# A two-layer trunk: RMS norms through token-major sums and a power on GpSimd, and the two heads of a tile in alternating matmuls

**Profiler page.** How to read it: one execution, slowest core, us unless ns; L and a number is a source line. 1 busy time by engine, 2 the same in 40 slices (tenths; PEclk the granted TensorE clock), 3 DMA queues, 4 the chain that set the end, 5 groups by cost and what they waited for, 6 DMA issues and landing times. The chain is left out here.

```text
span 2287.6 us, 27559 instructions
## 1 busy us (share of the span) xinstructions
PE 1681.0 (73%) x9054; PEld 874.2 (38%) x9054; DVE 585.2 (26%) x1316; ACT 450.4 (20%) x738; POOL 192.5 (8%) x354
## 2 busy tenths in 40 slices
PE   3979996865785877777774688954665987777774
PEld 1435444432333433333332344433343543333332
DVE  3133116456324101010101224146534111010112
ACT  2212324234121110101001312332322111101111
POOL 0000005400000000000001000037000000000000
PEclk9988998875797999999997798975577999999997
DMA  7810116840044999999995120110004999999993
GB/s 316 283 74 0 74 40 261 323 187 0 0 184 156 406 407 414 405 411 408 411 412 234 69 104 37 56 55 1 0 37 193 406 416 416 415 415 412 418 418 139
DMA packets 87672, 538.33 MB, mean 235 GB/s; under 512 B 13352, under 2 KB 14632, under 8 KB 27584
## 3 DMA queue, kind: packets, MB, share of 16 engines
q1 hardware_dynamic: 71616, 496.65, 53.5%
q0 software_dynamic: 9008, 28.35, 3.7%
q10 hardware_dynamic: 6992, 12.62, 1.4%
HBM read 511.33 MB, written 26.25 MB: 235 GB/s over the span
## 5 line engine op out<-in xcount | busy, mean ns | idle before, releaser
L540 PE MATMUL bank<-ring,featT 128*64 128x256 f32 (+1 forms) x2560 | 366.1, 431 | 100.6 <-DMA ring<-in_w_expert 71.8
L540 PE MATMUL bank<-featT 128*64 128x512 f32 (+5 forms) x1248 | 264.3, 523 | 73.4 <-DVE featT L1767 23.6
L540 PEld LDWEIGHTS bank<-ring,featT 128*64 128x64 f32 x2560 | 174.3, 138 | 281.8 <-DMA ring<-in_w_expert 130.0
L540 PE MATMUL bank<-hT,ring 128*128 128x512 f32 (+1 forms) x672 | 262.8, 549 | 25.0 <-ACT hT L906 23.2
L1762 DVE TENSOR_TENSOR featT<-featT,bank 128x256 f32<-128x256 f32 x64 | 27.0, 421 | 862.2 <-PE bank L540 862.2
L540 PEld LDWEIGHTS bank<-hT,ring 128*128 128x128 f32 x672 | 130.3, 198 | 146.5 <-issue 126.2
L540 PEld LDWEIGHTS bank<-featT 128*64 128x64 f32 (+2 forms) x1248 | 104.0, 155 | 197.9 <-issue 80.1
L540 PE MATMUL bank<-scratch 64*128 64x128 f32 (+1 forms) x496 | 71.1, 368 | 80.3 <-DVEq L1520 79.8
L540 PE MATMUL bank<-sq,mats 128*128 128x512 f32 (+1 forms) x116 | 59.8, 655 | 64.2 <-SPq L472 28.0
L540 PE MATMUL bank<-ring,hT 128*128 128x384 f32 (+1 forms) x256 | 97.9, 540 | 0.0
L540 PE MATMUL bank<-featT,ring 128*128 128x512 f32 (+1 forms) x256 | 86.6, 501 | 14.6 <-DVEq L1435 13.7
(11 more groups left out here) (224 smaller groups left out, 1752.6 us busy)
## 6 DMA issues: line engine op xcount, KB each, us to landing
ring<-in_w_expert SPq DMA_DIRECT2D x192, 1024.0 KB, 28.2
featT<-in_w_expert SPq DMA_DIRECT2D x96, 1024.0 KB, 28.7
ring<-in_w_mod SPq DMA_DIRECT2D x48, 1024.0 KB, 7.7
vtok<-in_w_expert SPq DMA_DIRECT2D x32, 1024.0 KB, 27.0
Wst<-in_w_expert SPq DMA_DIRECT2D x32, 1024.0 KB, 27.9
scratch<-in_w_expert SPq DMA_DIRECT2D x32, 1024.0 KB, 28.5
ring<-in_w_in SPq DMA_DIRECT2D x28, 1024.0 KB, 7.2
y_rows<-zeros POOLq DMA_DIRECT2D x1, 12288.0 KB, 49.0
```

Source lines behind the costliest of these rows:

```text
L540: return pe.matmul(out, lhsT, rhs, start=start, stop=stop, skip_group_check=True, **kw)
```

**Starting point.**

| | us |
|---|---|
| median of the timed runs (three, 2299.6 to 2300.68) | 2300.47 |
| the profiled execution | 2289.38 |
| its span | 2287.6 |

**Task.**

```python
def rms_norm(x, gain):
    y = x * lax.rsqrt(jnp.mean(x * x, axis=-1, keepdims=True) + 1e-6)
    return y * gain

# one layer
h = modulate(rms_norm(x, norm1), shift, scale)      # adaLN from SiLU(c)
z = h @ w_in                                        # one combined projection, split
# four mixers of 256 features (4 heads of 64): retention, GQA with normed q and k
# and rotary, bidirectional HGRN2 (a gated recurrence), differential attention.
# retention, HGRN2 and differential attention end in rms_norm per head
x = x + gate * (concat(mixers) @ w_out)
h2 = modulate(rms_norm(x, norm2), shift2, scale2)
x = x + gate2 * moe(h2)                             # router, top 2 of 32 experts
# at the end: rms_norm(x, norm_f)
```

**Modification.** Sums of squares come out token-major: 128 columns of `sq` are loaded as the weights, and one column of `ALL_MEAN` (or two of `HEAD_MEAN`, `head_sel`) moves, so a norm's means are a [128 tokens, up to 8] piece of a bank. VectorE adds `EPS` into `mean_sq` (`mean_of`), GpSimd raises it to −0.5 (`inverse_root`), and TensorE spreads the result over the features again (`spread`: `inv_rms` broadcast as weights, the identity moves) into a bank of a new job (`ss1b`, `gsb`, `osb`, `ss2b`, `ssfb`). VectorE's multiplies read that bank. The root on ScalarE, its bias and the reciprocals on VectorE go. In the differential attention the spread and multiply of a norm come one step after its mean. The first layer's `ss1b` stands behind the first modulation unit on TensorE.

Besides, `value_product` and the levels' scores take the two heads in turns, matmul by matmul. A value product waits for the weights of both heads at once; a level begins both banks first and ends both at its end.

The diff, cut to its core:

```diff
         else:
+            jobs += [(L, "osb", x) for x in spreads_beside(L, step)]
             jobs += [(L, "oss", x) for x in norms_beside(L, step)]
...
-                jobs += [(0, "mod", u)] + ([(0, "modT", u - 1)] if u else [])
+                jobs += [(0, "mod", u)] + ([(0, "modT", u - 1)] if u else [(0, "ss1b")])
             jobs.append((0, "modT", MOD_FIRST - 1))
+        else:
+            jobs.append((L, "ss1b"))
         jobs += [(L, *x) for x in PROJ_FIRST]
-        jobs += [(L, "gss", i) for i in range(3)]
+        jobs += [(L, "gss", i) for i in range(3)] + [(L, "gsb", i) for i in range(3)]
         jobs += [(L, "rope", f) for f in ROPED_FIRST]
         for j in range(2):
...
-        jobs += [(L, "oss", x) for x in range(4, len(NORMED))]
+        jobs += [(L, "oss", x) for x in range(4, len(NORMED))] + [(L, "osb", x) for x in range(4, len(NORMED))]
         jobs += [(L, "out", f) for f in range(KD)]
-        jobs.append((L, "ss2"))
+        jobs += [(L, "ss2"), (L, "ss2b")]
         jobs += [(L, "router"), (L, "routerT")]
         for i in range(len(tts)):
...
-        rs2 = sb("rs2", [P, 2, TOK])
-        rs = rs2[:, 0, :]
-        eps = sb("eps", [P, 1])
+        mean_sq = sb("mean_sq", [P, 4, 4, 2])
+        inv_rms = sb("inv_rms", [P, 4, 4, 2])
+        minus_half = sb("minus_half", [P, 4, 2])
...
+        head_sel = mats[:, 1, 0:P:HD]
...
-                        ins = mm(ps[:, lo:TOK], ALL_MEAN, sq[:, k % 2, lo:TOK], k == 0, k == KD - 1)
+                        for t in range(lo // P, 4):
+                            ins = mm(ps[:, t:t + 1], sq[:, k % 2, t * P:(t + 1) * P], ALL_MEAN[:, 0:1],
+                                     k == 0 and t == lo // P, k == KD - 1)
...
+                def head_squares(key, x, lo):
+                    ps = begin(*key)
+                    for t in range(lo // P, 4):
+                        ins = mm(ps[:, 2 * t:2 * t + 2], sq[:, x % 2, t * P:(t + 1) * P], head_sel, t == lo // P, t == 3)
+                    end(ins, key)
+
+                def spread(key, of, heads, lo):
+
+                    assert key == spread_key(of)
+                    ps = begin(*key)
+                    n = norms.index(of)
+                    pe.wait_ge(sem("inv_rms"), n + 1)
+                    for t in range(lo // P, 4):
+                        for h in range(heads):
+                            r = slice(P // heads * h, P // heads * (h + 1))
+                            ins = mm(ps[r, t * P:(t + 1) * P], inv_rms[:, n % 4, t, h:h + 1].to_broadcast([P, P // heads]),
+                                     IDENT, True, True, tile_position=(0, r.start))
+                    end(ins, key)
...
                 for i in range(3):
-                    ps = begin(L, "gss", i)
                     pe.wait_ge(sem("gsq"), L * PER_LAYER["gsq"] + i + 1)
-                    end(mm(ps[:, :], HEAD_MEAN, sq[:, i % 2, :], True, True), (L, "gss", i))
+                    head_squares((L, "gss", i), i, 0)
+                for i in range(3):
+                    spread((L, "gsb", i), (L, "gss", i), 2, 0)
...
-                    for hh in range(2):
-                        pe.wait_ge(sem("W_ready", mixer), L * HEADS + 2 * j + hh + 1)
-                        vh = j if mixer == "gqa" else 2 * j + hh
-                        vc = VCOL[mixer] + HD * vh
-                        for g in segs:
-                            parts = [(0, 0), (1, 1)] if g == 0 else [(4, 0), (5, 1), (2, 2), (3, 3)]
-                            for n, (w, t) in enumerate(parts):
+                    pe.wait_ge(sem("W_ready", mixer), L * HEADS + 2 * j + 2)
+                    for g in segs:
+                        parts = [(0, 0), (1, 1)] if g == 0 else [(4, 0), (5, 1), (2, 2), (3, 3)]
+                        for n, (w, t) in enumerate(parts):
+                            for hh in range(2):
+                                vh = j if mixer == "gqa" else 2 * j + hh
+                                vc = VCOL[mixer] + HD * vh
...
+                            for x in spreads_beside(L, step):
+                                spread((L, "osb", x), (L, "oss", x), 2, lo)
...
+                        heads = []
                         for hh in range(2):
                             r = slice(HD * hh, HD * hh + HD)
-                            Q, K = qk[r, m % 3, 0, :], qk[r, m % 3, 1, :]
-                            ps = begin(L, "hl", j, lev, hh)
-                            if lev < 9:
-                                for t in tts:
-
-                                    tq, tk = (t, t) if lev < 8 else (t ^ 1, t)
-                                    ins = mm(ps[:, t * P:(t + 1) * P], K[:, tk * P:(tk + 1) * P], Q[:, tq * P:(tq + 1) * P],
-                                             True, True)
-                            else:
-
-                                for s in range(2):
-                                    for dr in range(2):
-                                        ins = mm(ps[:, s * SEG:(s + 1) * SEG], K[:, dr * SEG + s * P:dr * SEG + s * P + P],
-                                                 Q[:, dr * SEG:(dr + 1) * SEG], dr == 0, dr == 1)
-                            end(ins, (L, "hl", j, lev, hh))
+                            heads.append((begin(L, "hl", j, lev, hh), qk[r, m % 3, 0, :], qk[r, m % 3, 1, :]))
+                        last = [None, None]
+                        if lev < 9:
+                            for t in tts:
+                                tq, tk = (t, t) if lev < 8 else (t ^ 1, t)
+                                for hh, (ps, Q, K) in enumerate(heads):
+                                    last[hh] = mm(ps[:, t * P:(t + 1) * P], K[:, tk * P:(tk + 1) * P],
+                                                  Q[:, tq * P:(tq + 1) * P], True, True)
+                        else:
+                            for s in range(2):
+                                for dr in range(2):
+                                    for hh, (ps, Q, K) in enumerate(heads):
+                                        last[hh] = mm(ps[:, s * SEG:(s + 1) * SEG], K[:, dr * SEG + s * P:dr * SEG + s * P + P],
+                                                      Q[:, dr * SEG:(dr + 1) * SEG], dr == 0, dr == 1)
+                        for hh in range(2):
+                            end(last[hh], (L, "hl", j, lev, hh))
...
-            def root(key, out, lo, done):
-
-                evac(key, out[:, lo:TOK], bank(key)[:, lo:TOK], ACT.Sqrt, done, bias=eps[:, 0:1])
-
...
-            pool.wait_ge(sem("small_ready"), 1)
             st = Steps(pool, sem("pool_steps"))
             did, settle = st.did, st.settle
+            pool.wait_ge(sem("mean_sq"), 1)
+            did(pool.tensor_tensor(inv_rms[:, 0, :, :], mean_sq[:, 0, :, :], minus_half[:, :, :], ALU.pow), sem("inv_rms"))
+            pool.wait_ge(sem("small_ready"), 1)
...
+            def inverse_root(key):
+
+                n = norms.index(key)
+                if n >= 4:
+                    wait_full(pool, spread_key(norms[n - 4]))
+                pool.wait_ge(sem("mean_sq"), n + 1)
+                did(pool.tensor_tensor(inv_rms[:, n % 4, :, :], mean_sq[:, n % 4, :, :], minus_half[:, :, :], ALU.pow), sem("inv_rms"))
+
             for L in range(LAYERS):
                 d, tts = dram[L], token_tiles(L)
+                if L:
+                    inverse_root((L, "ss1"))
+                for i in range(3):
+                    inverse_root((L, "gss", i))
...
                 for j in range(2):
                     for lev in range(1, LEVELS_ALL):
                         level_arguments(j, lev)
+                for x in range(len(NORMED)):
+                    inverse_root((L, "oss", x))
+                inverse_root((L, "ss2"))
...
-            def inverse_root(n, lo):
-
-                dve.wait_ge(sem("root"), n + 1)
-                did(dve.reciprocal(rs[:, lo:TOK], rs[:, lo:TOK]))
-                settle()
-
-            def normalized(n, lo, ready, per_layer):
-
+            def mean_of(key, heads, lo):
+
+                n = norms.index(key)
+                wait_full(dve, key)
+                if n >= 4:
+                    dve.wait_ge(sem("inv_rms"), n - 3)
+                src = bank(key)[:, heads * (lo // P):heads * 4].rearrange("p (t h) -> p t h", h=heads)
+                did(dve.tensor_scalar(mean_sq[:, n % 4, lo // P:4, 0:heads], src, EPS, None, ALU.add))
+                release(key)
...
                 for i in range(3):
-                    dve.wait_ge(sem("groot"), L * PER_LAYER["groot"] + i + 1)
-                    root_i = rs2[:, i % 2, :]
-                    did(dve.reciprocal(root_i, root_i))
-                    settle()
+                    mean_of((L, "gss", i), 2, 0)
+                for i in range(3):
+                    key = (L, "gsb", i)
+                    wait_full(dve, key)
                     f = featT[:, GQ + i, :]
```

(54 more changed lines are left out.)

44 lines of the change are left out of this document (21 added, 23 removed).

**Effect.** The edit saved 2.2% of the run time.

The changed kernel takes 2249.12 us (median, 2246.6 to 2250.2), against 2300.34 for the kernel before: a ratio of 0.9776, 95% interval [0.9759, 0.9793]. Forecast were 2225 (a ratio of 0.967) and a range of 2203 to 2268. The sign and the range held; two thirds of the forecast gain came. The profiled execution spans 2247.5 us, 40.1 less than the profiled one of before.

What follows compares the result with a forecast made beforehand. No engine was taken to bound the whole; chains of waits and TensorE's order bound the changed stages. Terms 19 + 13 + 7 + 5.5 + 3 + 16 + 5 + 6 = 74.5 us off the 2300.5 median gave 2225, range 2203 to 2268.

Steps and rivals of the forecast that it cites:

- The norms over a token row: 3.: Both layers' first norms, those before the routers and the last norm: 3 us won in all, the very first losing 1.
- Rival 4: TensorE's granted clock falls in the gated recurrence, so levels take 5.66 us: 28 us lost, 2253; chance 6%.
- Price of a power: One raising to −0.5 on GpSimd, which no row prices: taken as 0.8 us, between bounds of 0.40 and 4.0.
- the formula: Cost for a power of p us: 5(p − 0.8) + 2 x max(0, 3p − 3.2) + 3(p − 0.8) + 8 x max(0, p − 2).
- The query and key norms: Norms before the rotation, in both layers: the first rotary product starts 9.5 us sooner in each, 19 us in all.
- Head norms, differential attention.: Norms inside the differential attention: 13 us won in layer 0 (4 x 3.2), 7 in layer 1 (4 x 1.7).
- Heads in turns in the gated recurrence.: Two heads' matmuls overlap in levels and value products: 16 us won in layer 0, 5 in layer 1.
- Rival 1: In the gated recurrence heads don't overlap or DMA holds its pace: none or 8 of the 16 us, 2240; chance 9%.
- rival 3: GpSimd pays at each of six returns to the power from other work, 6 x 4.0 = 24 us: 2249; chance 8%.
- Value products elsewhere: 6.: Heads in turns outside the recurrence: retention 1.7 + 0.5 and 0.9 + 0.9 us, the attentions 2 together.
- Rival 2: A dear power on GpSimd, 2 to 4.8 us each: the kernel at 2240 to 2300 us; chance 17%.
- Rival 5: Slower kernel: the power a slow GpSimd routine above 4.8 us each; at 6 us, 104 lost, 2329; chance 10%.

Runs made afterwards that it cites:

- the kernel with wide means: The changed kernel with 128 columns of the mean matrix, instead of one, moving against each loaded block in the token-row mean loop: 2230.11 us, ratio 0.9706.

**Why the prediction came out as it did.**

**The step that failed: "The norms over a token row: 3."** It priced the new mean loop by its count of loads, "four loads per block instead of one", as a loss of 1 us in the first norm and of nothing that it names in the others, and it asked nothing of the level at which such a loop runs. By the nearest row, eight records in 1.02 us, 64 would take 8.2, less than the 9.3 of before; they took 13.81. The loads measured 0.115 us at the upper level and 0.21 at the lower, and these loops run mostly at the lower. 3 expected, −17.4 measured: 20 of the 24 to 35 us that are missing (by the profiles 75 − 40, by the medians 75 − 51), 4 of them the power's price (below). The run with more columns shows the cause of most of it: it brings 16 to 19 back. Rival 4 of the prediction asked whether the clock would fall, but in the recurrence, where the opposite came.

**Price of a power.** 1.64 for 0.8, inside its bounds of 0.4 and 4.0. By the formula 0.84 more costs 4 + 3.4 + 2.5 = 10; doubling the power gave 24 to 40 for its 32, and 34 by the stages. The query and key norms, 7.9 and 6.8 for 9.5 each, are short by about this in layer 0, by 1 more in layer 1. (The formula's two examples should read 15 at p = 2 and 59 at p = 4; nothing rests on them.)

**Head norms, differential attention.** 18.0 for 18 in layer 0. In layer 1, with the last norms, 4.0 for 8.5: the term "4 x 1.7" measured (23.99 − 23.08)/2 = 0.45 a norm over two periods. What was won at the reciprocal was given back by the spread: it was counted as coming "a step later" and hidden, though the next scores stand behind it on TensorE's queue. Moving it gave the 1.1 back. The same step failed in layer 0, where moving it gave 1.7 a period; that the 18 came all the same is luck, as the rest of a norm won about as much more than its term.

**Heads in turns in the gated recurrence.** 14.7 for 16 and 6.7 for 5. In layer 0 the size is right by luck. A plain level won 0.54, not 0.75: 16 records took 1.16, not 0.87. Rival 1 came in small part: at three levels near the tiles' ends TensorE waited 0.25 to 0.40 us for weights, and levels there took 4.8 to 4.9. So the 18 plain levels won about 7 for 13.5; the two long ones won their 2. The value products were to fall to 2.85; at the upper level they do, 2.81 in the kernel with wide means, but in the changed kernel they took 4.50 and 5.39 at a granted clock of 0.60 and 0.50, where 4.56 each was before. What made up for it is that levels at the lower level became rare, 6.5 us that no term had.

**The base.** The prediction took its saving from the profile and subtracted it from the median, 11 us above. By the profiles 40 of its 75 came; the 51 by the medians have 11 more, as the profile of before was a short execution and that of the changed kernel is at its median. That 2249 is also the figure of rival 3 is chance.

**Value products elsewhere: 6.** 1.2 with retention and GQA. Retention's first product of layer 0 won its 1.7 and layer 1's two their 1.8; the second of layer 0 lost 1.3, after the wait of 4.78 us and at the lower pace, and GQA won 1.0 in layer 0 and lost 1.8 in layer 1. The wait for both heads took the gain, as the prediction said of the attentions and not of retention.

**Rivals 2, 3 and 5** did not come: the power cost 1.64 at every return to it, the first included. Where the Trainium skill, "GPSIMD Engine Reference", § 2.1 Instruction dispatch, has the first call of freshly loaded code pay about 6 us, no power of this kernel shows such a start: the first, at 42.28 us, began 0.24 after the addition it waited for and took 1.64.

**What to carry to other kernels.**

Swapping which operand is loaded and which moves is not neutral: here 64 loads with one moving column took 13.8 us at TensorE's lower level and with 128 columns 9.3. Price such a loop at both levels, and try to sum first and load once (25 to 27 us here). Try a small matmul that joins two engines' chains behind the work that others wait for, even if TensorE seems to have no pause there (9 to 11 us here). And when a change touches several stages, pair the two profiles instruction by instruction before believing a total: here gains of 59 and losses of 19 made 40.

**What the runs showed that was not expected.**

Doing 128 times the columns for the same loads made the kernel 16 to 19 us faster (ratio 0.9706 against 0.9776). A small power on GpSimd costs 0.37 us and 0.16 more for each element of a partition. The kernel before varies from 2288 to 2307 us, and in the two profiles of it the difference lies in how many of twenty levels ran at TensorE's lower level (four and eight).
